# Interleaving two weight slots at two stage passages, with VectorE adding every residual tile

## The edit

The order of the tiles' last four becomes 2, 3, 0, 1. The second slot of the mixer and of the second feed-forward get buffers of their own (`xh`, `xl`, in space that is free by then), filled one slot earlier than the first slot's. TensorE does the second slot's tiles between those of the first: in the first half two tiles behind every two, in the second half of the feed-forward for the first four. The value slot is done in halves, its second half behind the whole of the first slot, with the norm's sums, its spread and the six modulation steps at other tiles of it. VectorE adds all residual tiles, each right behind its normed tile; GpSimd adds none there. Splits of later weights move in ScalarE's and VectorE's order.

```diff
...
 EPS = 1e-6
 NEG = -1e30
 
-ORDER = [7, 6, 5, 4, 0, 1, 2, 3]
-PAIR = [6, 4, 0, 2]
+ORDER = [7, 6, 5, 4, 2, 3, 0, 1]
+PAIR = [6, 4, 2, 0]
 COLS = slice(0, T // 2), slice(T // 2, T)
 
 HEADS = 4
...
          (1, "cg", {0: [("hz", 1, 0)], 1: [("hz", 1, 1)], 2: [("split", 0)], 4: [("split", 1)]}),
          (1, "hc", {}),
          (1, "bg", {0: [("conv", 1)]})]
-V_STEPS = {1: [("sums",)], 2: [("spread",), ("ada", 0), ("ada", 1)], 3: [("ada", 2), ("ada", 3), ("ada", 4), ("ada", 5)]}
+V_STEPS = {1: [("sums",)], 3: [("ada", 0), ("spread",), ("ada", 1)], 4: [("ada", 2), ("ada", 3)], 5: [("ada", 4), ("ada", 5)]}
 WORK = {}
 for _, _, during in MIXER:
     for k in sorted(during):
...
             gate2 = sb("gate2", [P, 2, T // 2], where=phase)
             with ExitStack() as inner:
                 ada_raw = sb("ada_raw", [P, 2, KD // 2, ADA], where=inner)
+            with ExitStack() as inner:
+                sb("beside", [P, 1024], where=inner)
+                xh = sb("xh", [P, SLOT], f32r, where=inner)
+                xl = sb("xl", [P, SLOT], f32r, where=inner)
             sh = sb("sh", [P, 3, KD // 2, T // 2], f32r, where=phase)
             sl = sb("sl", [P, 3, KD // 2, T // 2], f32r, where=phase)
             t4 = sb("t4", [P, KD // 2, CB], where=phase)
...
         xg_done, s_sum, s_hi, s_ready = sem("xg_done"), sem("s_sum"), sem("s_hi"), sem("s_ready")
         copied, joined, gate_ready, gate_silu, half_done = sem("copied"), sem("joined"), sem("gate_ready"), sem("gate_silu"), sem("half_done")
         rhi_done, rlo_done = sem("rhi_done"), sem("rlo_done")
+        ahead_hi = sem("ahead_hi")
         h7_done = sem("h7_done")
         ev_done, rs_done = sem("ev_done"), sem("rs_done")
         ada_in = [sem(f"ada_in{i}") for i in range(2)]
...
         BASE_IN = S_F1I, S_F2I
 
 
+        AHEAD = {S_MIX + 1: 1, S_F2I + 1: 2}
+
+        def weights(n):
+
+            return (xh, xl) if n in AHEAD else (wh[n % 2], wl[n % 2])
+
+
         X_BANK = (0, 1, 2, 3), (4, 5, 0, 1)
         X_COPY = {(0, 0): "dve", (0, 1): "dve", (0, 2): "act", (0, 3): "act", (1, 0): "act", (1, 1): "act", (1, 2): "dve", (1, 3): "dve"}
 
...
                     pool.dma_start(gbias[at:at + HEADS, :],
                                    a[name][0:1, HEADS * d:HEADS * d + HEADS].rearrange("o h -> h o")).then_inc(gates_in, 16)
 
-            def add_residual(stage):
-
-                for h in range(2):
-                    for q in range(1, 4):
-                        c = PAIR[q]
-                        pool.wait_ge(t_done, 8 * T_OF[stage] + 4 * h + q + 1)
-                        nc.gpsimd.tensor_tensor(xT[:, c:c + 2, COLS[h]], by_pair(tt[:, q % 2, :]), xT[:, c:c + 2, COLS[h]],
-                                                ALU.add).then_inc(x_odd, 1)
-
             def ada_load(i, b):
 
                 pool.dma_start(ada_raw[:, b, :, :], WAD[:, 4 * b:4 * b + 4, bass.ds(i * ADA, ADA)]).then_inc(ada_in[b], 16)
...
             pool.wait_ge(rlo_done, 2)
             nc.gpsimd.memset(gh[:].bitcast(fp32), 0.0)
             nc.gpsimd.memset(gl[:].bitcast(fp32), 0.0).then_inc(gpad, 1)
-            add_residual(1)
-
-            pool.wait_ge(slot_used, S_MIX)
+
+            pool.wait_ge(slot_used, S_MIX + 2)
             nc.gpsimd.memset(ql[:].bitcast(fp32), 0.0)
             nc.gpsimd.memset(vS[:, :, :, P:P + 1], 1.0)
             nc.gpsimd.memset(ux[:, :, 0:1], 0.0)
...
                         pool.wait_ge(E_done, u + 1)
                     row = 32 * (u % 2) + 2 * p + u // 2
                     pool.dma_start(Mb[:, u, :], spare[row:row + 1, :].partition_broadcast(P)).then_inc(row_in[u], 16)
-            add_residual(3)
 
             pool.wait_ge(slot_used, S_ATT)
             nc.gpsimd.memset(vph[:].bitcast(fp32), 0.0)
...
                 act.wait_ge(raw_full[n % 2], i * step + landed[n])
                 if n >= 2:
                     act.wait_ge(slot_used, i * 2 + (n - 1))
-                nc.scalar.activation(wh[n % 2][:], raw[n % 2][:], ACT.Copy).then_inc(hi_done, 1)
+                nc.scalar.activation(wh[n % 2][:], raw[n % 2][:], ACT.Copy).then_inc(hi_done, 2 if n + 1 in AHEAD else 1)
+
+            def hi_ahead(n):
+
+                act.wait_ge(raw_full[n % 2], landed[n])
+                nc.scalar.activation(xh[:], raw[n % 2][:], ACT.Copy).then_inc(ahead_hi, 1)
 
             def squares(stage, ready, banks=False):
                 for j, k in enumerate(ORDER):
...
                 squared(1, 3)
                 read_out(1, 3)
                 high(0, 2)
-                hi(last + 2)
                 high(0, 3)
                 root(stage, 1)
                 for q in range(4):
...
                 hi(base_out + 10)
                 unit(10)
                 first()
+                if not f:
+                    act.wait_ge(ada_step, 8)
+                    hi_ahead(S_MIX + 1)
                 hi(base_out + 11)
 
 
...
 
             def mixer_step(kind, *step):
                 if kind == "spread":
+                    hi(S_MIX + 2)
                     root(2)
-                    hi(S_MIX + 2)
                 elif kind == "rows" and step[0] == 0:
                     act.wait_ge(zr_done, 1)
                     nc.scalar.activation(zrow, zrow, ACT.Identity, bias=gbias[:]).then_inc(z_done, 1)
...
             hi(S_MO + 2)
             hi(S_MO + 3)
             load_root(1)
+            hi_ahead(S_F2I + 1)
             hi(S_MO + 4)
             carry_over(3, S_F2I - 1, "norm_mix_post", 2, "norm_ffn2_pre")
             ffn(1, 4, S_F2I, S_F2O, lambda: load_root(2))
...
             def lo(n, i=0):
 
                 dve.wait_ge(hi_done, i * 2 + (n + 1))
-                nc.vector.tensor_tensor(wl[n % 2][:], raw[n % 2][:], wh[n % 2][:].bitcast(fp32), ALU.subtract).then_inc(lo_done, 1)
+                nc.vector.tensor_tensor(wl[n % 2][:], raw[n % 2][:], wh[n % 2][:].bitcast(fp32), ALU.subtract).then_inc(lo_done, 2 if n + 1 in AHEAD else 1)
+
+            def lo_ahead(n):
+
+                dve.wait_ge(ahead_hi, AHEAD[n])
+                nc.vector.tensor_tensor(xl[:], raw[n % 2][:], xh[:].bitcast(fp32), ALU.subtract)
 
             def inverse(stage, bank):
 
...
                         nc.vector.tensor_tensor(target, gained_pair(o, h, q), spread.unsqueeze(1).to_broadcast([P, 2, T // 2]),
                                                 ALU.mult).then_inc(t_done, 1)
 
-                def added(h):
-                    c = PAIR[0]
-                    dve.wait_ge(t_done, base + 4 * h + 1)
-                    nc.vector.tensor_tensor(xT[:, c:c + 2, COLS[h]], by_pair(tt[:, 0, :]), xT[:, c:c + 2, COLS[h]], ALU.add).then_inc(x_ready, 1)
+                def added(h, q):
+                    c = PAIR[q]
+                    dve.wait_ge(t_done, base + 4 * h + q + 1)
+                    nc.vector.tensor_tensor(xT[:, c:c + 2, COLS[h]], by_pair(tt[:, q % 2, :]), xT[:, c:c + 2, COLS[h]],
+                                            ALU.add).then_inc(x_odd if q else x_ready, 1)
 
                 def low(h, q):
                     for j in (2 * q, 2 * q + 1):
...
                 nc.vector.tensor_copy(h7[:, COLS[0]], ps[:, 7, COLS[1]]).then_inc(h7_done, 1)
                 half_variance(stage, 7, 0)
                 normed(0, 0)
-                added(0)
+                added(0, 0)
                 normed(0, 1)
+                added(0, 1)
                 low(0, 0)
                 normed(0, 2)
-                squares_added(1, 1)
+                added(0, 2)
                 low(0, 1)
                 normed(0, 3)
+                added(0, 3)
+                squares_added(1, 1)
+                low(0, 2)
                 squares_added(1, 2)
-                low(0, 2)
                 low(0, 3)
                 half_variance(stage, 5, 1)
-                if early:
-                    lo(last + 2)
                 normed(1, 0)
-                added(1)
+                added(1, 0)
                 normed(1, 1)
+                added(1, 1)
                 low(1, 0)
                 normed(1, 2)
+                added(1, 2)
+                low(1, 1)
+                normed(1, 3)
+                added(1, 3)
                 if not early:
                     next_squares(0, 0)
-                low(1, 1)
-                normed(1, 3)
+                low(1, 2)
                 if not early:
                     next_squares(0, 1)
-                low(1, 2)
                 low(1, 3)
                 if early:
                     next_squares(0, 0)
                     next_squares(0, 1)
-                else:
-                    lo(last + 2)
                 next_squares(1, 0)
                 next_squares(1, 1)
 
...
                 def plain(i):
 
                     initial = isinstance(i, int) and i == 0
-                    if initial:
+                    if initial and not f:
                         inverse(stage, 4)
                     lo(base_in + (2 if f or not initial else 3), i)
+                    if initial and f:
```

(93 more changed lines are left out.)

## What the kernel has to compute

```python
for l in range(DEPTH):
    h = swiglu(rmsnorm(x, norm_ffn1_pre[l]), w_ffn1_in[l], w_ffn1_out[l])
    x = x + FFN_RESIDUAL_SCALE * rmsnorm(h, norm_ffn1_post[l])
    h = mixer(rmsnorm(x, norm_mix_pre[l]), w_mix_in[l], ...)
    x = x + rmsnorm(h, norm_mix_post[l])
    h = swiglu(rmsnorm(x, norm_ffn2_pre[l]), w_ffn2_in[l], w_ffn2_out[l])
    x = x + FFN_RESIDUAL_SCALE * rmsnorm(h, norm_ffn2_post[l])
```

## Where the time went without the edit

| | |
|---|---|
| median of three runs | 1546.67 us |
| the profiled execution | 1545.35 us |
| span of its profile | 1543.7 us |
| mean granted clock of TensorE | 0.996 |
| busy: TensorE | 1517.8 us (98%) |
| busy: VectorE | 1017.0 us (66%) |
| busy: ScalarE | 715.6 us (46%) |
| busy: GpSimd | 53.9 us (3%) |

### Its profile

The page is one execution under the profiler, slowest core; times in us unless marked ns, Lnnn a source line. Parts: engine busy times, 40 slices in busy tenths (PEclk is TensorE's granted clock), DMA queues, the critical chain, the costliest instruction groups (busy, mean ns, idle before and its releaser), DMA issues.

```text
span 1543.7 us, 22935 instructions
## 1 busy us (share of the span) xinstructions
PE 1517.8 (98%) x8869; PEld 1334.7 (86%) x8869; DVE 1017.0 (66%) x1209; ACT 715.6 (46%) x1045; POOL 53.9 (3%) x101
## 2 busy tenths in 40 slices
PE   8999999999999999999999998999999999999998
PEld 7999998888888889899999887788888888888887
DVE  5988886667776647888885325678888765422243
ACT  6544553236565327544443224566666543312134
POOL 1000000002000002000000001000000000000001
PEclk9999999999999999999999999999999999999999
DMA  5233326651432231233333232232222132332321
GB/s 194 83 110 109 109 77 243 233 172 39 120 92 66 82 109 56 89 104 106 98 96 137 82 109 55 55 83 55 70 65 82 55 109 82 110 109 82 109 82 55
DMA packets 134910, 153.23 MB, mean 99 GB/s; under 512 B 3601, under 2 KB 123533, under 8 KB 134845
## 3 DMA queue, kind: packets, MB, share of 16 engines
q1 hardware_dynamic: 131584, 137.38, 28.4%
q0 software_dynamic: 3024, 14.88, 2.8%
q10 hardware_dynamic: 236, 0.06, 0.0%
HBM read 150.08 MB, written 2.23 MB: 99 GB/s over the span
## 4 chain that ended last, share of the span: by engine, by line
PE 94%; DVE 3%; ACT 1%; issue 1%; POOL 0%; DMA 0%; DVEq 0%; ACTq 0%
PE ps L2265 21%; PE ps L2267 21%; PE ps L2266 21%; PE ps L2463 16%; PE ps L2468 8%; PE ps L2621 1%; PE ps L2721 1%; PE ps L2731 1%; DVE al L1491 1%; PE ps L2704 1%; PE ps L2730 1%; PE ps L2703 1%; PE ps L2346 0%; DVE tt L1479 0%; PE ps L2574 0%
## 5 line engine op out<-in xcount | busy, mean ns | idle before, releaser
L2265 PE MATMUL ps<-ah,wh 128*128 128x512 f32 (+1 forms) x1392 | 531.7, 382 | 8.7 <-DVE al L1491 5.1
L2267 PE MATMUL ps<-ah,wl 128*128 128x512 f32 (+1 forms) x1392 | 519.6, 373 | 0.0
L2266 PE MATMUL ps<-al,wh 128*128 128x512 f32 (+1 forms) x1392 | 518.9, 373 | 0.0
L2265 PEld LDWEIGHTS ps<-ah,wh 128*128 128x128 f32 x1392 | 263.3, 189 | 54.9 <-DVE al L1491 6.5
L2267 PEld LDWEIGHTS ps<-ah,wl 128*128 128x128 f32 x1392 | 262.6, 189 | 46.6
L2266 PEld LDWEIGHTS ps<-al,wh 128*128 128x128 f32 x1392 | 263.1, 189 | 41.6
L1391 DVE TENSOR_TENSOR wl<-raw,wh 128x2048 fp32r<-128x2048 f32 x55 | 126.0, 2290 | 177.8 <-ACT wh L766 177.4
L766 ACT ACTIVATE wh<-raw 128x2048 fp32r<-128x2048 f32 x56 | 107.0, 1911 | 215.0 <-PE ps L2267 211.3
L2463 PE MATMUL ps<-al,wh 128*128 128x256 f32 x576 | 141.3, 283 | 0.0
L2463 PE MATMUL ps<-ah,wh 128*128 128x256 f32 x576 | 141.3, 283 | 0.0
L2463 PEld LDWEIGHTS ps<-al,wh 128*128 128x128 f32 x576 | 110.6, 192 | 0.1
(11 more groups left out here) (386 smaller groups left out, 2305.8 us busy)
## 6 DMA issues: line engine op xcount, KB each, us to landing
raw<-in_w_ffn_in SPq DMA_DIRECT2D x74, 512.0 KB, 3.6
raw<-in_w_ffn_out SPq DMA_DIRECT2D x22, 1024.0 KB, 4.9
raw<-in_w_in SPq DMA_DIRECT2D x36, 512.0 KB, 5.0
raw<-in_w_in SPq DMA_DIRECT2D x14, 1024.0 KB, 5.7
ada_raw<-in_w_ada POOLq DMA_DIRECT2D x8, 1536.0 KB, 7.0
raw<-in_w_mix_in SPq DMA_DIRECT2D x10, 1024.0 KB, 5.4
raw<-in_w_ffn_in SPq DMA_DIRECT2D x7, 1024.0 KB, 5.1
raw<-in_w_mix_out SPq DMA_DIRECT2D x4, 1024.0 KB, 5.0
```

The lines of the kernel that those rows point to most:

```text
L2265: nc.tensor.matmul(bank, w[0], m[0], start=start, stop=False, skip_group_check=shared)
L2266: nc.tensor.matmul(bank, w[0], m[1], start=False, stop=False, skip_group_check=shared)
L2267: return nc.tensor.matmul(bank, w[1], m[0], start=False, stop=stop, skip_group_check=shared)
```

## Forecast, written ahead of the run

It took TensorE as the bound at both passages, nearly always busy. First passage plus 0.5, second plus 0.9 and most of 1.5 for a lowered clock, on 1546.67, gave 1548.8 us, range 1544.8 to 1551.2.

## On the chip

About level: a run takes 0.13% more time than it did.

The changed kernel takes 1547.85 us (median of 20 runs, 1546.88 to 1549.45), the one before 1545.28 us over as many; the ratio is 1.0013, 95% interval 1.0007 to 1.0019. That is some 2.0 us more, a small but real loss (the medians lie 2.6 us apart). The profiled spans agree: 1545.7 us against 1543.7. Executions of one kernel differ by as much (the one before lies between 1544.69 and 1547.51 us), so a difference of half a microsecond between two single traces is weak evidence.

What follows compares the result with a forecast made beforehand.

Steps and rivals of the forecast that it cites:

- the idle time between the tiles and the low clock behind it: First passage, TensorE: idle 1.32, 1.05 and 0.86 us plus some 1.7 us of low clock; most of the 4.9 us goes.
- the first tile behind a second add: First passage: the first tile comes about 0.6 us later because a second add precedes it.
- The wait forecast for the half sums: First passage: a new wait of 0.3 us for the half sums.
- the decisive step: At the scores: TensorE arrives at 409.4, not 412.92, and waits 3.9 us for VectorE's chain ending near 413.3; net plus 0.5.
- The step that was off in size: Mixer norm: squares summed late and VectorE splitting a weight first put the inverse root at about 396.1, not 394.12.
- The chain behind it: From the inverse root to q's last low half: some 18 us serial on VectorE, 0.8 given back by the moved weight split.
- The clock behind that wait: Behind the wait at the scores: the clock can drop for about as long as before, 1.5 us, most of it counted.
- The second passage was forecast at plus 0.9 us: First slot ends late, at 618.8; high part, low part, root and gate follow in series, gate ending at 626.1, not 625.3.
- Its waits came out as described: Second passage: waits of about 0.6 us (first tile) and 1.7 us (half sums) stand in for the old ones.
- GpSimd's adds are dear and VectorE's cheap: First passage: GpSimd's adds, 1.5 to 1.7 us each, go; VectorE takes 0.69 us.

## Review

### Why the prediction was right in direction and nearly so in size

The forecast was 2.1 us more (1546.67 to 1548.8, range 1544.8 to 1551.2), most likely within 0.2%. Measured were 1547.85 us against 1545.28 in the larger set of runs, ratio 1.0013 (1.0007 to 1.0019), about 2.0 us more. In the traces 0.8 of them arise by the start of the second passage, 0.7 in it and 0.5 at the norm behind the second feed-forward. The main cause of the loss: the change moves TensorE 4.3 us forward at the first passage, and the serial work behind that passage does not come forward with it. From the inverse root of the mixer's norm a chain of some 17 us on VectorE and ScalarE leads to the low half of q, without which the scores can't start. The root comes 1.05 us later than before (395.17 against 394.12 us) and the chain ends 0.3 us later (412.33 against 412.01); it used to end 0.9 us ahead of TensorE. Now TensorE waits 3.7 us for it, 3.4 of them because it is early, and then runs at a granted clock of 0.57 from 412 to 416 us. With the root summed and spread inside the first slot, ahead of its last two tiles, and the modulation steps and one weight split moved to suit, the wait fell to 0.74 us, the clock stayed at 1.00, and the kernel took 1543.86 us, 0.9985 of the one before (0.9976 to 0.9994).

Point by point:

- That the idle time between the tiles and the low clock behind it (4.9 us in all) would go was right. TensorE was idle 3.23 us between the tiles of the first passage before and 0.6 us after, the 0.6 being the first tile behind a second add, as forecast. The forecast listed the idle time as 1.32, 1.05 and 0.86 us; by the trace it is two long waits, 1.27 and 1.80 us, and short ones of 0.16 us together. The sum is not touched by that. The wait forecast for the half sums (0.3 us) did not show.
- That most of this would be lost again at the scores was the decisive step, and it held. Forecast: TensorE there at 409.4, the chain done at 413.3, a wait of 3.9 us. Measured: there at 408.64, done at 412.33, a wait of 3.7 us.
- The step that was off in size: the inverse root was put at 396.1 us, by late sums and a split of a weight, and came at 395.17. The sums were not late (TensorE began them at 390.43 us, before at 390.32); behind them stand a modulation step of TensorE (0.90 us) ahead of the root's spread and VectorE's split, which ends at 394.96. The chain behind it took 17.2 us, as forecast (18 less 0.8). Hence the scores start 0.5 us earlier than before, not 0.5 later.
- The clock behind that wait was held possible and priced at 1.5 us, "most of it" counted; the total of 1548.8 leaves room for 0.7 of it, about half. It cost about 1.6, for from the first score to the transposes it took 5.35 us against 3.72: the matmuls from 412.38 to 415.7 us followed each other at 0.43 us instead of 0.23, as at the lower of the two levels, 1.2 GHz instead of 2.4. The two misses nearly cancel: the passage cost 0.8 us by the next one's start, where the forecast had 1.2. That the total was met within 0.1 us is therefore in part luck.
- The second passage was forecast at plus 0.9 us (the forecast's own times of the gate, 626.1 and 625.3, give 0.8) and cost 0.72. With everything there put back, the same stretch took 32.92 us again instead of 33.65. Its waits came out as described: 0.6 us for the first tile, 1.3 for the half sums (1.7 forecast), then 1.0 and 1.4 for root and gate. By the trace the last two arise since interleaving ends the first slot later (619.28 us against 616.36), and the high part of the next weight may only be made then. With only the root and gate moved ahead of the weight split, the first matmul behind the passage came 0.6 us earlier and waited 1.6 us for the split; that kernel took 1547.25 us, which the times do not tell from the changed one.
- That GpSimd's adds are dear and VectorE's cheap was right and understated. It was priced by the adds (1.5 to 1.7 us against 0.69), but GpSimd's add also held up VectorE: the low half of a tile took 0.85 us on average at the first passage before and 0.48 after. With VectorE's adds alone, nothing interleaved, the kernel took 1545.52 us, ratio 0.9994 (0.9985 to 1.0003), which the times cannot tell from no change. The first score came 1.3 us earlier there, by the clock: TensorE still waited 3.2 us between the tiles, but its clock stayed at 1.00.
- Not forecast: 0.5 us at the norm behind the second feed-forward. The stretch from its first scaled tile to the attention's first high half takes 16.96 us against 16.52, with a clock of 0.77 against 0.84 from 950 to 972 us. The kernel with the first passage alone changed has 17.7 us there and the one with the second passage's root ahead 17.8, the one with the mixer norm's root ahead 16.55 and the one with VectorE's adds alone 16.5. The instructions are the same, so it hangs on how they fall against the clock. The three with the longer stretch are those with the wait of 3.7 us at the scores, but each is one execution, and the kernel before by itself varies from 1544.69 to 1547.51 us; what decides it stays open.

### What to carry to other kernels

When the engine that bounds a stage is moved forward, look for the next serial chain that it will meet and ask where that chain starts: here TensorE came 4.3 us forward, met a chain that had ended only 0.9 us ahead of it, and lost the gain in one wait and a low clock 30 us on. Move the start of the chain with the same edit (here the sums of a norm: VectorE had their last operand ready at 386.6 us, and TensorE took them up at 390.43). A weight buffer that is freed by the end of a slot gets dearer when the slot is stretched by interleaving: make and split the next weight before the dependent scaling only if its buffer is free by then.

### What the runs showed of the hardware

The adds of GpSimd slowed VectorE and not only themselves. The lines of the low half from 358 to 388 us (line, engine, operation, shapes, count, busy us and mean ns), first of before, then of after:

```profile
L1491 DVE SCALAR_TENSOR_TENSOR al<-xT,par,ah 128x256 fp32r<-128x256 f32 x16 | 12.9, 854 | 0.0
```

```profile
L1506 DVE SCALAR_TENSOR_TENSOR al<-xT,par,ah 128x256 fp32r<-128x256 f32 x16 | 7.0, 478 | 0.0
```

The same instruction, at 478 ns without GpSimd beside it, took up to 1529 ns with an add of GpSimd (1.47 us) under way. One such pair, in the trace of before:

```profile
381.88 1.68 POOL L689 TENSOR_TENSOR xT<-tt,xT 128x512 f32<-128x512 f32 x1 [1.36 <-DVE tt L1479]
382.33 1.52 DVE L1491 SCALAR_TENSOR_TENSOR al<-xT,par,ah 128x256 fp32r<-128x256 f32 x1
```

Of the 16 low halves of that passage six are slow, 1368 to 1529 ns, one beside each of the six adds, and each of the six ends 0.28 us after its add (here 383.85 against 383.56); the other ten take 470 to 479 ns. With VectorE's adds alone all 16 take 476 to 485 ns. Over the kernel VectorE took on twelve adds and was busy 4.2 us less. The Trainium skill, in "SBUF — State Buffer", section "SBUF: two separate sides", calls the port pair of VectorE and GpSimd an exclusive lock held for the whole instruction, taken by a VectorE instruction with two inputs in SBUF against a GpSimd one that reads SBUF; by that rule a low half that comes while the add is under way should last until the add has ended, and the trace agrees, with the 0.28 us above.

The clock: two waits of 1.27 and 1.80 us, 13 us apart, were followed by a clock of 0.64 and 0.94 in the two stretches of 4 us from 380 us on. Four waits of 0.62, 1.21, 0.47 and 0.93 us at the same passage (VectorE's adds alone) were not, though they add up to as much, and neither were waits of 0.40 and 1.65 us at the second passage before, nor of 0.62, 0.36 and 2.12 us there with VectorE's adds alone. One wait of 3.7 us was followed by 0.57, and one of 0.74 us by 1.00.
